# Layer C's head stages at later places in the common order

### Which function is being tuned?

```python
q, fx, v, gate = jnp.split(u, [HK_C, 2 * HK_C, 2 * HK_C + D_C], axis=-1)
g = jnp.logaddexp(jnp.log(lb), jnp.log1p(-lb) + jax.nn.log_sigmoid(fx))
k = (1.0 - lb) * jax.nn.sigmoid(-fx)
o, new_c = hgrn2_scan(q * (DK_C ** -0.5), k, v, g, s_c)      # state S per head: 128 x 128
o = o * lax.rsqrt(jnp.mean(o * o, axis=-1, keepdims=True) + EPS)
o = o * c_norm_w * jax.nn.silu(gate)
h = h + o @ w_out
```

### Which lines change?

Only numbers in the order change. In the time of head h the order was g(h), kv, S(h-1), f(h), o(h-1), ln, q(h), hn(h-1), v, fin(h-1), exp, A(h); it becomes g(h), fin(h-2), A(h-1), f(h), kv, S(h-1), ln, q(h), v, o(h-1), exp(h), hn(h-1). The sample stages and the products op are moved too. No instruction is added or taken away, and buffers stay as they are.

```diff
-HEAD = {"g": 0.0, "f": 0.16, "fs": 0.32, "ln": 0.34, "q": 0.36, "hk": 0.42, "exp": 0.60, "hl": 0.62, "A": 0.82, "hkv": 0.90, "hc": 0.98,
-        "kv": 1.08, "S": 1.10, "ho": 1.22, "o": 1.30, "hn": 1.42, "fin": 1.52}
+HEAD = {"g": 0.0, "f": 0.22, "ln": 0.40, "q": 0.42, "fs": 0.34, "hk": 0.60, "hl": 0.62, "exp": 0.75, "hkv": 1.05, "A": 1.16, "hc": 1.20,
+        "kv": 1.36, "S": 1.38, "ho": 1.50, "o": 1.74, "hn": 1.95, "fin": 2.05}
 
 
 def head_order(ps):
...
     for p in range(8):
-        out += [(2 * p - 0.48, "v0", p), (2 * p + 0.50, "v1", p)]
+        out += [(2 * p - 0.42, "v0", p), (2 * p + 0.58, "v1", p)]
     for half in range(2):
-        out += [(8 * half + 8.70 + 0.25 * c, "op", 8 * half + c) for c in range(8)]
+        out += [(8 * half + 9.10 + 0.25 * c, "op", 8 * half + c) for c in range(8)]
     return [(st, i) for _, st, i in sorted(out)]
```

### Where does the old version spend its time?

The page is one execution under the profiler, slowest core; times in us unless marked ns, Lnnn a source line. Parts: engine busy times, 40 slices in busy tenths (PEclk is TensorE's granted clock), DMA queues, the critical chain, the costliest instruction groups (busy, mean ns, idle before and its releaser), DMA issues.

```text
span 2972.4 us, 31953 instructions; the slowest of 8 cores (2956.2 to 2972.4 us)
## 1 busy us (share of the span) xinstructions
PE 1822.9 (61%) x10598; PEld 970.2 (33%) x10598; DVE 1398.6 (47%) x2199; ACT 1200.8 (40%) x1828; POOL 231.5 (8%) x159
## 2 busy tenths in 40 slices
PE   3557646521566666776647456665647776787586
PEld 2223323311234334334333322233223344444333
DVE  1443454656444555555553332336353455555534
ACT  2574444410043444434432257444443355545422
POOL 1000000000002222121220000000000000000000
PEclk9778768555687887887868778785867788899786
DMA  8013203044443434253332401220204233253202
GB/s 135 3 27 50 36 1 43 1 99 127 100 57 71 85 78 93 65 79 78 86 78 44 133 10 29 43 43 1 43 0 63 37 38 42 36 64 43 36 15 82
DMA packets 194181, 162.93 MB, mean 55 GB/s; under 512 B 6963, under 2 KB 176191, under 8 KB 193702
## 3 DMA queue, kind: packets, MB, share of 16 engines
q0 software_dynamic: 118608, 84.45, 21.3%
q1 hardware_dynamic: 75414, 76.44, 8.7%
HBM read 209.84 MB, written 35.80 MB: 83 GB/s over the span
## 4 chain that ended last, share of the span: by engine, by line
PE 44%; DVE 19%; ACT 16%; issue 14%; DMA 6%; DVEq 1%; SPq 0%; ACTq 0%; POOL 0%; POOLq 0%
PE pb L525 17%; PE pb L858 4%; PE pb L956 4%; PE pb L808 4%; DVE c_U L1808 3%; DMA s_S<-sbs 2%; PE pb L716 2%; PE pb L660 2%; PE pb L598 1%; DVE c_kt L1782 1%; DVE xnT L1491 1%; DMA bss<-s_S 1%; ACT xnT L1259 1%; ACT sq L1061 1%; PE pb L876 1%
## 5 line engine op out<-in xcount | busy, mean ns | idle before, releaser
L525 PE MATMUL pb<-xnT,wb 128*128 128x512 bf16 (+1 forms) x3040 | 625.9, 362 | 49.1 <-DVE xnT L1491 24.3
L525 PEld LDWEIGHTS pb<-xnT,wb 128*128 128x128 bf16 x3040 | 268.3, 103 | 372.8 <-issue 142.6
L858 PE MATMUL pb<-wb,xnT 128*128 128x256 bf16 x1024 | 140.6, 305 | 66.6 <-DVE hs_ktm L1772 37.1
L876 PE MATMUL pb<-identB,c_kt 128*128 128x128 bf16 x256 | 30.9, 297 | 208.7 <-DVE c_kt L1782 208.7
L808 PE MATMUL pb<-xnT,wb 128*128 128x512 bf16 (+1 forms) x640 | 144.0, 362 | 19.0 <-ACT xnT L1259 19.0
L956 PE MATMUL pb<-mixT,wb 128*128 128x512 bf16 x512 | 127.6, 412 | 30.2 <-DVE mixT L1833 20.7
L858 PEld LDWEIGHTS pb<-wb,xnT 128*128 128x128 bf16 x1024 | 110.5, 109 | 97.7 <-issue 71.1
L525 PE MATMUL pb<-mixT,wb 128*128 128x512 bf16 (+1 forms) x640 | 123.5, 354 | 29.6 <-DVE mixT L1542 27.2
L1751 DVE TENSOR_SCALAR c_sg<-c_sg,dv 128x1040 f32<-128x1040 f32 (+1 forms) x32 | 26.2, 817 | 182.0 <-ACT c_g L1307 182.0
L1522 DVE TENSOR_TENSOR gi<-gi,rr 128x1040 f32<-128x1040 f32 (+1 forms) x16 | 19.7, 1233 | 174.5 <-ACT rr L1123 174.5
L1955 POOL DMA_DIRECT2D wb<-c_w_in x64 | 56.9, 892 | 547.7 <-PE pb L525 328.1
(11 more groups left out here) (313 smaller groups left out, 3752.9 us busy)
## 6 DMA issues: line engine op xcount, KB each, us to landing
wb<-c_w_in POOLq DMA_DIRECT2D x64, 512.0 KB, 7.7
wb<-ab_w_in POOLq DMA_DIRECT2D x22, 1024.0 KB, 10.6
cs<-hs_S SPq DMA_DIRECT2D x16, 1024.0 KB, 5.6
xin<-xp SPq DMA_DIRECT2D x4, 2048.0 KB, 12.0
wb<-ab_w_out POOLq DMA_DIRECT2D x8, 1024.0 KB, 9.5
bss<-s_S SPq DMA_DIRECT2D x8, 1024.0 KB, 5.3
wb<-ple_gate POOLq DMA_DIRECT2D x8, 1024.0 KB, 8.5
wb<-c_w_out POOLq DMA_DIRECT2D x8, 1024.0 KB, 8.4
```

Source lines behind the costliest of these rows:

```text
L525: i = T.matmul(pb[:, 0:tn], lhsT=w[:, kc, fcol:fcol + 128], rhs=src[:, kc, t0:t0 + tn], start=kc == 0, stop=kc == kcs - 1)
L858: i = T.matmul(pb[:, j * 256:(j + 1) * 256], lhsT=xnT[:, kc, t0:t0 + 128], rhs=wv[:, kc, :], start=kc == 0, stop=kc == 7)
L876: i = T.transpose(pv[:, j * 128:(j + 1) * 128], c_kt[s][:, j * 128:(j + 1) * 128], identB[:])
```

### How fast was the old version?

| what | value |
|---|---|
| time, median of 3 runs | 2964.27 us (2963.32 to 2964.44) |
| time of the profiled execution | 2973.41 us |
| span of the profiled core | 2972.4 us |
| busy: PE, DVE, ACT, POOL | 1822.9, 1398.6, 1200.8, 231.5 us |
| chain that ended last: PE, DVE, ACT, issue, DMA | 44%, 19%, 16%, 14%, 6% |
| PE's idle time before the transposes of c_kt (L876), all 32 heads | 208.7 us |
| layer C, pass 0: stretch 892 to 1590 us; pass 1: stretch 2363 to 2857 us | 698 and 494 us |
| granted TensorE clock, pass 1, 2363 to 2600 us and 2600 to 2665 us (where products op lie between the heads) | 0.87 and 0.97 |

### What was predicted before the run?

The prediction took layer C to be bound by a ring of waits, not an engine. About 45 us less in pass 1 and 105 in pass 0, together 150, gave 2815 us, range 2745 to 2890.

### What happened to the run time?

The edit saved 5.4% of the run time.

| | before | after |
|---|---|---|
| median time | 2963.81 us | 2803.73 us |
| ratio | 1 | 0.946 (95% interval 0.9441 to 0.9478) |
| profiled span | 2972.4 us | 2802.4 us |
| layer C, pass 0 | 706.3 us | 592.5 us |
| layer C, pass 1 | 502.5 us | 457.2 us |

A forecast was written before the change was run, and what follows sets the result against it.

The forecast's parts named there:

- a ring of waits: Layer C: waits, not an engine, set the time; a head takes 27.1 us in pass 1, 40.4 in pass 0.
- the new ring: Layer C: transposes of k need the "O" pair fin empties; 23 to 24.5 us a head, about 45 us less in pass 1.
- q and v cover the wait for the state: Layer C, before o: the projections q and v cover TensorE's wait for the state; no separate size given.
- The squares' exposed time: Layer C: the squares follow o directly after the change, leaving about 1.5 us exposed.
- the same ring with GpSimd's operations in it: Layer C, pass 0: about 32 us a head against 38 to 40, some 7 us for 15 heads, about 105 us.
- GpSimd's term: Layer C, pass 0: GpSimd's two operations fall on exp and fin, adding 6 us to a head's 23.
- The samples and the pace: Layer C, pass 0: the samples' stages and TensorE's pace add 3 us to a head's time.
- Heads with the output projection's products (op) between them are full and gain nothing: Layer C: heads with op between them are already full, gain nothing; pass 1's gain counted for some 14 heads.
- the wait for k: Layer C, before the transposes: TensorE's stand for k's decayed form, 208.7 us over all heads, goes with A later.
- The way to end slower: Layer C: f, q, v at slow pace, samples' stages wait for GpSimd ahead of fin; about 3010 us; slower: chance 0.07.

### Why was the prediction right, and what it left out?

The forecast was 2815 us, 150 less than before; measured were 2803.73 us, 160.1 less. The main cause: in the order of before, TensorE came to a head's transposes of k before VectorE had made the decayed k, and stood there 208.7 us in all; after, the next head's gate projection stands in between, and the stand is 103.2 us. With only this move (stage A, which is those transposes and the products of k and q, behind the next head's gate projection, and the samples' state products behind it too), layer C lost 89.1 of the 159.2 us that the whole change takes from it (55.2 in pass 0, 33.9 in pass 1). With the samples' transposes also behind v it lost 112.9, since v's products then no longer run at TensorE's slow pace behind a wait (63.6 us in pass 0 in place of 88.7). And with A and fin (the gating of the head before) put ahead of the gate projection, all else as changed, the time was 2959.14 us, 0.9963 of before: without the projection in the wait, the later places of the other stages bring next to nothing in this order (what they bring with A and fin at their old places was not run). Pace is a part of the whole gain: in layer C TensorE was busy 824.6 us before and 781.3 after, 43.3 less, with the same products.

Point by point:

- **That a ring of waits (each step waits for the one before, round to the same step of the next head) bounds the layer, and not an engine.** Right. The span fell by 170 us while VectorE's busy time stayed (1398.6 and 1400.9 us), and in pass 1 a head became 3 us shorter again when the transposes were taken out of the new ring (the point on it below).
- **That q and v cover the wait for the state before the outputs.** Right: TensorE's wait before the output products (L903) fell from 52.0 to 12.0 us.
- **The new ring of pass 1: the transposes need the PSUM pair that fin, the gating of the head before, empties, 23 us a head, 24.5 with f's products at the slow pace, about 45 us less.** Right in mechanism and size: 23.94 us a head with f at 5.08 us, 45.3 us less, and the chain that ended last runs through the steps that the forecast added up: transposes, f, kv, the state's steps, ln, the exponentials, head norm, fin. The squares' exposed time, put at 1.5 us, was 1.28. With the transposes moved to another pair in pass 1, a head took 20.6 to 21.0 us.
- **Pass 0: the same ring with GpSimd's operations in it, about 32 us a head, about 105 us less.** Right, a little low: 30.5 us a head and 113.9 us less. GpSimd's term was put at 6 us; VectorE's step on q took 5.98 us in place of 1.22, so 4.8. The samples and the pace were put at 3; 30.5 - 23.9 - 4.8 leaves 1.8. The Trainium skill, SBUF — State Buffer, "Who interferes with whom", says that a VectorE instruction with two SBUF inputs contends with a GpSimd instruction that reads SBUF, and that the lock on their shared pair of ports is exclusive. The trace agrees: the step took 5.98 us from 1066.76, and GpSimd's second operation ended at 1071.66, 1.1 us before the step did.
- **Heads with the output projection's products (op) between them are full and gain nothing.** Wrong in both passes. Three heads of pass 0 from v to v, 1221.91 to 1365.63 us before, took 143.7 us, and 125.8 after (1151.53 to 1277.36). Three of pass 1, from one eviction of v to another, took 92.9 us before (from 2599.13) and 86.2 after (from 2449.75). So part of the closeness is chance: the 45 us of pass 1 were counted as 14 plain heads, and these heads' gain was left out.
- **What it left out: the samples' products had to move as well.** The prediction let the wait for k go in both passes with A's later place. With A alone moved, the kernel took 2946.57 us, pass 0 was 13.8 us longer than before, and the gate projection stood 98.4 us there for a pair that the samples' state products held. My expectation for that run, 2830 us, missed it too: I had counted the gate projection as free to run. A head's stage is free only if its PSUM pair is.
- **The way to end slower: TensorE at the slow pace in f, q and v alike, 28 and 42 us a head, about 3010 us.** It did not come: after, f alone ran slowly (5.08 us in that head of pass 1), q and v took 3.62 and 3.66. But the gain hangs on one place in the order: with A and fin both ahead of the gate projection, a head of pass 1 takes 3.6 us more than after, one of pass 0 6 us more, and nearly all of the gain is gone (2959.14 us).

What stays open: the last 46.3 us (159.2 - 112.9) come with the later places of kv, o, hn and fin, the earlier f and the moved op, on top of the rest. Which of them brings how much was not run.

### What carries over to other kernels?

When engines walk one common list in order, look at what ends the longest wait of the engine that paces the stage, and put independent work of the next item in front of it. Then check that this work can get its buffer: a PSUM pair held by a side product moved the wait and left the time where it was (720.2 us against 706.3 in pass 0). After that the next ring shows itself by a new releaser of the same wait (fin's result `mixT` in place of the decayed k, `c_kt`), and another pair for it gave 31.0 us more.

### What did the runs show of the hardware that was not expected?

GpSimd's work shows up as VectorE's. In the order of before with only A and the samples' stages hkv, hc and hk at later places, a step of 1.28 us on VectorE took 8.30, beside two GpSimd operations of 3.60 that follow each other directly. A small step waits as well: one of 16 columns, 0.17 us elsewhere, took 3.33 us beside one such operation. Whether a waiting step gets in between two of them varied. After the change, VectorE's step on q met two in a row in 13 heads of pass 0 and waited for both each time (5.20 to 7.97 us). In the order with only A and those samples' stages moved, the step of 16 columns met two in a row in 14 heads, ended with the first in 12 of them (3.33 us) and waited for both in two (6.90 us):

```profile
L1831 DVE TENSOR_TENSOR mixT<-c_rs,hs_o x16: 174/3332/6902, 942.4 to 1475.2; 128x16 bf16<-128x16 f32 x16
```

(The three times are the shortest, the median and the longest in ns.) What decides it, no run here shows.

And a short stand costs more than itself: after the stand of 3.87 us before the transposes, f's sixteen products took 5.08 us in place of 3.6, at a granted TensorE clock of 0.71 (2341.9 to 2347 us) where it was 1.00 in the same head's q and v (2349 to 2355 us). The granted clock of the plain heads of pass 1 was 0.87 before (2363 to 2602 us) and 0.92 after (2244 to 2459 us).
